# Layer norms on rows of tokens in a two-block forward pass, and products formed with tokens on partitions

## The chip, the cores and the metric

One core of one Trainium2 chip (trn2) runs the program. The metric is the device time of one execution in microseconds (us). PE is the matmul engine (TensorE), PEld its weight loads, DVE is VectorE, ACT is ScalarE, POOL is GpSimd, SP is SyncE.

## The reference

x is 256 tokens of 1024 features, all float32. Two blocks follow each other.

```
first block
  h = x + hybrid_mixer(rms_norm(x))
  h = h + peer_ffn(rms_norm(h))          # wq -> keys -> top 16 of 128x128 experts; 16384 experts in all
                                         # a = gelu(u @ down.T) * gates;   out = a @ up
  y = rms_norm(h, final_norm)
second block, ALPHA = 4 ** 0.25
  mix = conformer_conv(y)                # pw1, GLU, 31-tap causal conv, layer norm, SiLU, @ pw2 + b_pw2
  x = layer_norm(ALPHA * y + mix)                                             # mix0
  x = layer_norm(ALPHA * x + grouped_moe(x, experts of layer 0))              # ffn0
  mix = diff_attention(x, k, v)          # ... @ w_o;   k, v, q from the same x (kvq)
  x = layer_norm(ALPHA * x + mix)                                             # mix1
  out = layer_norm(ALPHA * x + grouped_moe(x, experts of layer 1))            # ffn1
layer_norm(x, g, b) = (x - mean) * rsqrt(mean((x - mean)^2) + 1e-5) * g + b   # over the 1024 features
grouped_moe: 16 experts in 4 groups; each token takes the best group and the best 2 experts in it;
             out = sum over its experts of gate * (silu(x @ w_gate) * (x @ w_up)) @ w_down
```

## The kernel before, in words

**Layout.** Activations lie with features on the 128 partitions: `h[p, k, t]` is feature 128 k + p of token t, k from 0 to 7. Every weight matrix is streamed in halves of 128 x 1024 float32 (512 KB, one "chunk" below), 812 in all, by SP through a ring of six slots. ScalarE copies a chunk to its rounded high part (`split_hi`, L503 to L509), DVE subtracts that from the original to get the low part (`split_lo`, L511 to L515), and `three` (L711) forms each product as high x high, high x low, low x high (L713, L714, L715). x has its own two halves, `xh` and `xl`. A slot of the ring is free when the low part is made (in the first block when PE has used the chunk); the high part's buffer, three and later four chunks deep, when PE has used it. So per chunk the order is SP, ACT, DVE, PE, each waiting on semaphores; each engine runs its own list of instructions strictly in the order written.

**`project`** (L717) makes two feature tiles per unit: a 128x128 piece of the weight is stationary and 256 tokens of x move, 24 matmuls of 256 columns per chunk. `project_rows` and the v part of `kvq_half` do it the other way round.

**`up`** (`accumulate`, L938) is half of the first block's expert part: 64 units of two chunks, 128 experts a chunk. The activations `act` of those experts (256 tokens) move against eight 128x128 pieces of the chunk, three products each, into banks 4 to 7, which collect over the whole stage. `residual` (L2025) then adds the banks to h.

**Final norm and `pw1`.** The squares of h go to PE, which sums them over partitions with a matrix of 1/1024 (`averaged`, L752; 256 columns); ScalarE takes the root, DVE the reciprocal (`rms_apply`, L1726), then h is scaled and split. POOL waits for the end of this norm before it loads `in_lam` and `in_slots` (L679, L680); DVE waits for both before `lam`, and ScalarE for `lam` before it makes the diagonals of the convolution. `pw1` follows; DVE does 19 of the 31 taps and bounds that stage.

**Layer norms** `conv`, `mix0`, `ffn0`, `mix1`, `ffn1`: `pre` = ALPHA h + product is made per pair of feature tiles, `moments` sums `pre` and its squares with the same 1/1024 matrix, `layer_norm` (DVE L2096, ACT L1498) computes mean square, variance, root, reciprocal, centres, scales and applies g and b per pair. `keep_busy` (L745) fills PE's waits with matmuls of zeros.

**`experts(layer)`** (PE L1037, ACT L1586, DVE L2139). Router logits from h, the transposes of h to tokens on partitions (`flipped_half`), DVE's ranking into groups and places, then the gather: matmuls of the transposed h with a 0/1 matrix `pick_t` give `gxh`, `gxl`, five slots of 128 tokens. Their first slot is copied to `xh`, `xl` (L1606, L2233) and the first gate (`up_`, four chunks) starts. `one_pass` does one group's four experts; the passes 0 to 2 run in a loop, 3 behind it, and a fifth only if a group has over 128 tokens (with the inputs used it isn't taken: 812 chunks are loaded). The pass's result is split into `yh`, `yl` (L1582, L2288). The return multiplies them with `pick_s` over five slots, 8 x 10 matmuls of 256 columns, features on partitions (L1122); the unused fifth slot is zeroed by POOL. In the branch without a fifth pass DVE raises `lo_ready` only behind the last `yl`, and SP's loads for `kvq` wait for that.

## Time and profile before

| | |
|---|---|
| median of 3 runs | 2266.93 us (2263.85 to 2272.97) |
| profiled execution, its own time | 2268.28 us |
| its span, first to last instruction | 2266.5 us |
| mean granted TensorE clock | 0.969 |
| PE busy in the span | 2160.7 us (95%), 14694 matmuls |
| DVE, ACT busy | 1601.6 us (71%), 1303.5 us (58%) |
| weights loaded | 812 chunks of 512 KB, 4.4 us each from issue to landing (median) |

Busy time of PE counts matmuls that wait in the pipe as well, and their ends are modelled, so the distance between the starts of two matmuls is the better measure of their price. A granted clock of 1.00 is 2.4 GHz, of 0.50 1.2 GHz; a window's PEclk is the mean over it. In a timeline row the two first numbers are start and length in us, `x8` after the shapes merges eight instructions, and the bracket gives the engine's idle time before it and what ended it.

### The profile page before, as it was taken

The page shows a single profiled execution, that of the slowest core. Times are in us where ns is not written, and L with a number is a line of the kernel's source. Part 1 is how long each engine was busy: PE and PEld are TensorE (multiplying, and loading weights), DVE is VectorE, ACT ScalarE, POOL GpSimd, SP SyncE. Part 2 cuts the span into 40 slices and gives each one's busy share as a digit, 9 for nine tenths or more (in the row PEclk, how much of TensorE's full clock was granted, in tenths as well). Part 3 has the DMA queues.
Part 4 walks back from the last instruction along what each step waited for, and adds up shares of the span by engine and source line. Part 5 has one row for each costly group of instructions (what it writes and reads, how often), then busy time and mean ns, then how long its engine had stood idle before and what let it go on. Part 6 is the DMA issues. An engine that isn't in the chain of part 4 may idle for free.

```text
span 2266.5 us, 40286 instructions
## 1 busy us (share of the span) xinstructions
PE 2160.7 (95%) x14694; PEld 1985.4 (88%) x14694; DVE 1601.6 (71%) x2315; ACT 1303.5 (58%) x1986; POOL 17.9 (1%) x38
## 2 busy tenths in 40 slices
PE   7999998999999999999999898999998989999996
PEld 7999977999999999999999797788887878788885
DVE  4665465689977886555555695699996654799994
ACT  4334444444567775444444554588885663587873
POOL 1000000000000000000000000000000000000000
PEclk8999999999999999999999999899999998899998
DMA  5444514555544445555555331299996431599992
GB/s 197 164 163 168 176 38 149 177 177 181 180 159 140 140 133 169 181 185 181 181 184 181 114 112 38 99 370 369 364 362 253 131 112 38 185 369 368 366 364 91
DMA packets 119078, 436.92 MB, mean 193 GB/s; under 512 B 13418, under 2 KB 13461, under 8 KB 118320
## 3 DMA queue, kind: packets, MB, share of 16 engines
q1 hardware_dynamic: 117072, 426.82, 53.6%
q0 software_dynamic: 1888, 8.49, 1.2%
q8 instruction: 79, 1.29, 0.2%
q14 instruction: 39, 0.32, 0.1%
HBM read 431.59 MB, written 3.67 MB: 192 GB/s over the span
## 4 chain that ended last, share of the span: by engine, by line
PE 87%; DVE 8%; ACT 3%; issue 1%; DMA 1%; POOL 0%; DVEq 0%; SPq 0%; ACTq 0%; POOLq 0%
PE bank L713 25%; PE bank L714 25%; PE bank L715 25%; PE bank L912 3%; DVE pre_t L2088 2%; PE bank L755 2%; PE bank L1093 1%; DVE wl L515 1%; PE bank L853 1%; PE bank L829 1%; PE bank L1005 1%; DMA rbias<-in_rbias 0%; PE bank L1122 0%; PE bank L1165 0%; ACT wh L509 0%
## 5 line engine op out<-in xcount | busy, mean ns | idle before, releaser
L509 ACT ACTIVATE wh<-ring 128x1024 fp32r<-128x1024 f32 x812 | 856.3, 1059 | 585.1 <-PE bank L715 558.1
L713 PE MATMUL bank<-xh,wh 128*128 128x256 f32 x3232 | 929.6, 288 | 26.9 <-DVE xl L555 18.5
L714 PE MATMUL bank<-xl,wh 128*128 128x256 f32 x3232 | 918.2, 284 | 0.0
L715 PE MATMUL bank<-xh,lows 128*128 128x256 f32 x2848 | 808.7, 284 | 0.0
L515 DVE TENSOR_TENSOR lows<-ring,wh 128x1024 fp32r<-128x1024 f32 x372 | 454.2, 1224 | 333.7 <-ACT wh L509 332.5
L713 PEld LDWEIGHTS bank<-xh,wh 128*128 128x128 f32 x3232 | 624.0, 193 | 35.1 <-issue 26.9
L714 PEld LDWEIGHTS bank<-xl,wh 128*128 128x128 f32 x3232 | 624.2, 193 | 2.5 <-issue 2.4
L515 DVE TENSOR_TENSOR wl<-ring,wh 128x1024 fp32r<-128x1024 f32 x440 | 529.5, 1223 | 97.3 <-ACT wh L509 91.9
L715 PEld LDWEIGHTS bank<-xh,lows 128*128 128x128 f32 x2848 | 549.4, 193 | 0.0
L713 PE MATMUL bank<-wh,xh 128*128 128x512 f32 (+1 forms) x672 | 253.9, 378 | 9.7 <-issue 6.1
L715 PE MATMUL bank<-wh,xl 128*128 128x512 f32 (+1 forms) x672 | 249.3, 371 | 0.0
L714 PE MATMUL bank<-wl,xh 128*128 128x512 f32 (+1 forms) x576 | 222.3, 386 | 0.0
L713 PEld LDWEIGHTS bank<-wh,xh 128*128 128x128 f32 x672 | 128.6, 191 | 33.5 <-issue 10.9
L715 PEld LDWEIGHTS bank<-wh,xl 128*128 128x128 f32 x672 | 128.6, 191 | 23.7
L714 PEld LDWEIGHTS bank<-wl,xh 128*128 128x128 f32 x576 | 110.3, 192 | 21.9
L715 PE MATMUL bank<-xh,wl 128*128 128x256 f32 x384 | 109.4, 285 | 0.0
L713 PE MATMUL bank<-wh 128*128 128x512 f32 x256 | 102.8, 401 | 5.3 <-DVE wh L2260 5.3
L714 PE MATMUL bank<-wl,wh 128*128 128x512 f32 x256 | 102.3, 400 | 0.0
L715 PE MATMUL bank<-wh 128*128 128x512 f32 x256 | 102.1, 399 | 0.0
L715 PEld LDWEIGHTS bank<-xh,wl 128*128 128x128 f32 x384 | 74.5, 194 | 0.0
L1987 DVE TENSOR_TENSOR h<-const,slot_t 128x512 f32<-128x512 f32 x86 | 57.9, 687 | 12.9 <-PE bank L912 12.8
L713 PEld LDWEIGHTS bank<-wh 128*128 128x128 f32 x256 | 48.7, 190 | 17.6 <-DVE wh L2260 5.7
(295 smaller groups left out, 2084.8 us busy)
## 6 DMA issues: line engine op xcount, KB each, us to landing
ring<-in_weights SPq DMA_DIRECT2D x812, 512.0 KB, 4.4
bias_rows<-big POOLq DMA_DIRECT2D x1, 1536.0 KB, 6.3
h<-in_x POOLq DMA_DIRECT2D x1, 1024.0 KB, 8.2
big<-in_keys POOLq DMA_DIRECT2D x1, 1024.0 KB, 6.6
kept_h<-h POOLq DMA_DIRECT2D x1, 1024.0 KB, 10.4
h<-kept_h POOLq DMA_DIRECT2D x1, 1024.0 KB, 5.0
att_t<-bias_rows POOLq DMA_DIRECT2D x8, 128.0 KB, 2.3
out<-h SPq DMA_DIRECT2D x1, 1024.0 KB, 3.9
```

What stands on the lines that cost most here:

```text
L509: nc.scalar.activation(hi, ring[:, x % RING, :], ACT.Copy).then_inc(hi_ready, 1)
L515: nc.vector.tensor_tensor(lo, ring[:, x % RING, :], hi.bitcast(F32), ALU.subtract)\
L713: nc.tensor.matmul(out, w[0], x[0], start=start, stop=False, **kw)
L714: nc.tensor.matmul(out, w[0], x[1], start=False, stop=False, **kw)
L715: return nc.tensor.matmul(out, w[1], x[0], start=False, stop=stop, **kw)
L755: last = nc.tensor.matmul(out[:, 0:T], ones_d[:, :], src[:, k, :], start=(k == 0), stop=(k == DT - 1))
L829: last = nc.tensor.matmul(out, qk[row:row + HD, ft, qt * P:(qt + 1) * P], qk[row:row + HD, 12 + ft, 0:n], start=True, stop=True)
L853: last = nc.tensor.matmul(bank[tb[i % 2][1]][:, T:T + P], v1[:, kt, at:at + P], pt1[:, i % 2, n * P:(n + 1) * P], start=(n == 0), stop=(n ...
L912: last = nc.tensor.matmul(spread_bank(g)[:, :, tk], b[:, tk, :], a[:, tk, :], start=True, stop=True)
L1005: last = nc.tensor.transpose(bank[2][:, f * P:(f + 1) * P], hid[:, f * P:(f + 1) * P], ident)
L1987: vx.tensor_tensor(onehots(g)[c], C("iota").unsqueeze(1).broadcast_to([P, GROUP, P]), slot_t[:, c, g * GROUP:(g + 1) * GROUP].unsqueeze(2) ...
L2088: vx.scalar_tensor_tensor(pre[:, k, :], glu[:, k, i:i + T], V("w_dw", i * 8 + k), pre[:, k, :], ALU.mult, ALU.add).then_inc(dve_step, 1)
```

## The change

- `up`: the 128 x 128 activations (experts by tokens) are stationary and 512 features of the chunk move: 12 matmuls of 512 columns per chunk, one bank for each half of the features of each half of the tokens. For the addition, h is turned to tokens on partitions during `wq` (`turn_h`), kept in DRAM and read back.
- Final norm: on rows of tokens; the sum of squares comes with the activation, and the scaling happens in the matmuls that turn the rows back (a diagonal of the scales moves).
- `pw2` and `w_o` are formed with tokens on partitions (`project_wide`, another order of the same weights), into banks that already hold ALPHA h (`clear_rows`, `add_rows`).
- `mix0`, `mix1`, `ffn0`, `ffn1`: statistics over the row by DVE's `bn_stats` and `bn_aggr`, normalised rows, turned back with `turn_rows`, g and b then applied per feature (`row_features`). `ffn1` stays in rows and is stored as tokens in four pieces, with g and b broadcast (`last_gb`).
- The first gate reads `gxh`, `gxl` directly; ACT and DVE split two more chunks ahead of the copy to `xh`, `xl`.
- The return gives tokens on partitions into banks with ALPHA h in them: 32 matmuls of 512 columns, the fifth slot only in its branch. DVE raises `lo_ready` ahead of the last `yl`.
- Logits come before the transposes for the gather; their sigmoid is one instruction; tables of ScalarE are loaded early by a one-element activation (`load_table`).

```diff
 def accumulate(x, src, turns=0, final=False):
-    for n in range(DT):
-        last = three(bank[4 + n // 2][:, n % 2 * T:n % 2 * T + T],
-                     [v[:, n * P:(n + 1) * P] for v in w], src,
-                     False, final and n % 2 == 1, skip_group_check=True)
+    for n in range(2 * TT):
+        tt, c = divmod(n, 2)
+        last = three(bank[4 + n][:, :], [v[:, tt * P:(tt + 1) * P] for v in src],
+                     [v[:, c * HALF:(c + 1) * HALF] for v in w],
+                     False, final, skip_group_check=True)
+        if final and n < 3:
+            last.then_inc(up_bank, 1)
...
 for j in range(8):
     project("wq", j, "ffn")
+    if j < 4:
+        turn_h(j)
...
-            power("final", sq2, bank[3])
-            keep_busy(12)
+            keep_busy(14, 3)
+            for q in range(4):
+                for k in (2 * q, 2 * q + 1):
+                    for tt in range(TT):
+                        pe.wait_ge(row_scaled, tt + 1)
+                        last = nc.tensor.matmul(bank[4 + q][:, k % 2 * T + tt * P:k % 2 * T + (tt + 1) * P],
+                                                x_tok[:, tt, k * P:(k + 1) * P], scales[:, tt, :],
+                                                start=True, stop=True)
+                last.then_inc(final_t, 1)
...
+            def project_wide(name, split):
+                for n in range(8):
+                    c, kp = divmod(n, 4)
+                    w = [v.rearrange("p (k n) -> p k n", k=2) for v in arrived(2 * C0[name] + n)]
+                    for tt in range(TT):
+                        for k in (2 * kp, 2 * kp + 1):
+                            if n < 4 and tt == 0:
+                                split_in(split, k, DT)
+                            last = three(MIX[tt][c][:, :], [v[:, k, tt * P:(tt + 1) * P] for v in (xh, xl)],
+                                         [v[:, k % 2, :] for v in w], False, k == DT - 1,
+                                         skip_group_check=True)
+                        if kp == 3 and tt == 0:
+                            last.then_inc(row_bank, 1)
+                    last.then_inc(half_done, 1)
+
+            def turn_rows(name, tt):
+                banks, x = MIX if name.startswith("mix") else FFN, rows_in(name)
+                for c in range(2):
+                    pe.wait_ge(row_b if c else row_a, 2 * ROWS[name] + tt + 1)
+                    for k in range(4):
+                        at = (4 * c + k) * P
+                        last = nc.tensor.transpose(banks[tt][c][:, k * P:(k + 1) * P], x[:, tt, at:at + P], ident)
+                    last.then_inc(row_t, 1)
...
-            keep_busy(16)
-            for j in range(4):
-                project("pw2", j, "silu")
+            clear_rows(MIX)
+            for tt in range(TT):
+                for c in range(2):
+                    add_rows(MIX[tt][c], h_biased, ident, tt, c)
+            keep_busy(8, 5)
+            project_wide("pw2", "silu")
...
-                pe.wait_ge(xg_ready, 5 * layer + 1)
-                up_(layer, 0, 0, 0, -4)
+                up_(layer, 0, 0, 0, -4, (gxh, gxl))
+                pe.wait_ge(xg_ready, 5 * layer + 1)
...
-                for n in range(DT):
-                    out = bank[[6, 7, 0, 1][n // 2]][:, n % 2 * T:n % 2 * T + T]
-                    for i in range(5):
-                        for c, v in enumerate((yh, yl)):
-                            last = nc.tensor.matmul(out, v[:, i, n * P:(n + 1) * P], pick_s[:, i, :],
-                                                    start=(i + c == 0), stop=(i + c == 5))
+                for tt in range(TT):
+                    for c in range(2):
+                        add_rows(FFN[tt][c], h, alpha_i[:, :], tt, c)
+                    for i in range(4):
+                        if tt == 0 and i == 0:
+                            pe.wait_ge(y_done, 5 * layer + 4)
+                        if tt == 0 and i == 3:
+                            pe.wait_ge(y_done, 5 * (layer + 1) + 1)
+                        for c in range(2):
+                            last = back(i, tt, c, stop=(i == 3))
+                            if i == 3:
+                                last.then_inc(row_bank, 1)
...
+            def mix_rows(layer):                      # DVE
+                name = f"mix{layer}"
+                row_sums(name, 0, 0)
+                row_sums(name, 1, 0)
+                for tt in range(TT):
+                    row_sums(name, tt, 1)
+                    row_moments(tt)
+                    row_scales(name, tt)
+                for tt in range(TT):
+                    row_features(name, tt, "ln_mix_g", "ln_mix_b", 8 * layer)
...
+            def mix_rows(layer):                      # ACT
+                name = f"mix{layer}"
+                for tt in range(TT):
+                    row_scales(name, tt)
+                load_table(ACT.Sigmoid)
+                for tt in range(TT):
+                    row_features(name, tt, "ln_mix_g", "ln_mix_b", 8 * layer)
...
+            for q in range(4):                        # ACT, final norm, behind the four pairs of xh
+                sc.wait_ge(x_ready, 4 * SPLITS["final"] + q + 1)
+                for k in (2 * q, 2 * q + 1):
+                    ins = act_(h[:, k, :], bank[4 + q][:, k % 2 * T:k % 2 * T + T], ACT.Copy,
+                               scale=V("final_norm", k))
+                ins.then_inc(normed, 1)
...
-                    ve.wait_ge(y_done, 5 * layer + 5) # DVE, branch without a fifth pass
-                    ve.sem_inc(lo_ready, PASS)
+                    ve.wait_ge(lo_ready, 2 * C0[f"moe{layer}"] + 4 * PASS)
+                    ve.sem_inc(lo_ready, PASS)
+                    y_low(3)
+                    ve.wait_ge(y_done, 5 * layer + 5)
```

`clear_rows` is four matmuls of zeros with 512 columns, `add_rows` four matmuls of 128 columns for each of the four banks. `row_scales` is, per half of the tokens, one root on ACT, a reciprocal and a shift on DVE, and then half the features scaled by each of the two.

## Rows read from the trace of the kernel before

**Rows 1.** The page's section 4, by engine.
```profile
PE 87%; DVE 8%; ACT 3%; issue 1%; DMA 1%; POOL 0%; DVEq 0%; SPq 0%; ACTq 0%; POOLq 0%
```

**Rows 2.** Windows; columns: us, busy of each engine, PEclk, DMA share, GB/s.
```profile
884.00:1253.00 369.00, 368.89 (x3072) 368.69 (x3072) 195.86 (x192) 168.24 (x191) 0.00 (x0) 1.00 0.54 181
...
1898.50:1919.20 20.70, 19.27 (x94) 16.09 (x93) 7.73 (x11) 8.52 (x16) 1.84 (x2) 0.81 0.00 1
2232.70:2266.50 33.80, 18.02 (x113) 16.78 (x112) 11.11 (x16) 10.04 (x17) 0.00 (x0) 0.79 0.08 32
```

**Rows 3.** Timeline in `up`; columns: start us, us, engine, line, operation, count.
```profile
1224.84 0.28 PE L714 MATMUL bank<-xl,wh 128*128 128x256 f32 x1
...
1224.96 0.28 PE L715 MATMUL bank<-xh,lows 128*128 128x256 f32 x1
```

**Rows 4.** Timeline in the first expert pass, PE alone.
```profile
1502.64 0.40 PE L713 MATMUL bank<-wh,xh 128*128 128x512 f32 x1
...
1504.97 0.40 PE L714 MATMUL bank<-wl,xh 128*128 128x512 f32 x1
```

**Rows 5.** Timeline around the final norm of the first block.
```profile
1255.29 1.28 DVE L2029 TENSOR_TENSOR h<-h,bank 128x512 f32<-128x512 f32 x2
...
1268.12 0.35 PE L713 MATMUL bank<-xh,wh 128*128 128x256 f32 x1 [2.16 <-DVE xl L555]
...
1270.45 0.54 POOL L679 DMA_DIRECT2D norm_t<-in_lam  x1 [393.37 <-DVE h L1732]
...
1275.11 0.23 DVE L2058 TENSOR_TENSOR norm_t<-norm_t 128x64 f32<-128x64 f32 x1 [3.56 <-DMA slot_t<-in_slots]
```

**Rows 6.** Timeline at the start of `pw2`, and a window inside it.
```profile
1377.23 0.36 PE L713 MATMUL bank<-xh,wh 128*128 128x256 f32 x1 [2.47 <-DVE xl L555]
...
1381.58 0.58 PE L713 MATMUL bank<-xh,wh 128*128 128x256 f32 x1
...
1387.00:1398.00 11.00, 11.00 (x96) 11.00 (x95) 4.88 (x5) 4.63 (x7) 0.00 (x0) 1.00 0.53 182
```

**Rows 7.** Timeline of norm mix0 and its table load.
```profile
1404.16 0.84 ACT L1521 ACTIVATE norm_t<-bank,vec 128x256 f32<-128x256 f32 x2 [4.81 <-PE bank L715]
...
1423.37 1.28 ACT L1592 ACT_TABLE_LOAD   x1
...
1424.67 0.26 ACT L1592 ACTIVATE small<-bank 128x16 f32<-128x16 f32 x2
...
1424.96 0.19 DVE L2149 TENSOR_TENSOR small<-small,rbias 128x32 f32<-128x32 f32 x1 [6.19 <-ACT small L1592]
```

**Rows 8.** Timeline between the gather and the first gate of the experts.
```profile
1453.43 1.06 ACT L1606 ACTIVATE xh<-gxh 128x1024 fp32r<-128x1024 f32 x1
...
1455.49 0.47 PE L713 MATMUL bank<-wh,xh 128*128 128x512 f32 x1 [3.06 <-issue]
```

**Rows 9.** Timeline of the experts' return and norm ffn0.
```profile
1736.26 1.08 ACT L1582 ACTIVATE yh<-bank 128x512 fp32r<-128x512 f32 x2 [8.87 <-PE bank L715]
...
1739.89 0.38 PE L1122 MATMUL bank<-wh,yh 128*128 128x256 f32 x1 [3.67 <-DVEq L2309]
...
1765.50 0.55 PE L713 MATMUL bank<-wh,xh 128*128 128x256 f32 x1 [3.59 <-DVE xl L555]
```

**Rows 10.** Timeline ahead of `w_o`.
```profile
1871.37 3.04 PE L1210 MATMUL bank<-const,norm_t 128*128 128x128 f32 x13 [3.51 <-DVE norm_t L2368]
```

**Rows 11.** Timeline of the end.
```profile
2232.79 1.08 ACT L1582 ACTIVATE yh<-bank 128x512 fp32r<-128x512 f32 x2 [8.79 <-PE bank L715]
...
2262.23 0.35 SPq L641 DMA_DIRECT2D out<-h  x1
```

**Rows 12.** Timeline, prices of 128-column work.
```profile
1276.06 4.20 ACT L1483 ACTIVATE att_t<-const,vec 128x128 f32<-128x128 f32 x14
...
1501.50 0.60 PE L1005 MATMUL bank<-const,pre_t 128*128 128x128 f32 x4
1501.86 0.48 PE L713 MATMUL bank<-wh,xh 128*128 128x512 f32 x1
```

More of the change, by code:

```diff
@@ L97 @@
 UNIT_BANKS = 3
-_unit_counts = [(n, k) for n, k in _counts if n not in ("up", "moe0", "moe1")]
+_unit_counts = [(n, k) for n, k in _counts if n not in ("up", "pw2", "moe0", "w_o", "moe1")]
 U0, _n = {}, 0
@@ L981, in one_pass @@
+            for unit in range(U0["pw1"] + 5, U0["pw1"] + 8):
+                evacuated(pe, unit)
+            pe.wait_ge(biased_h, 1)
+            clear_rows(MIX)
[4 more added lines that the diff above has]
+            project_wide("pw2", "silu")
             def one_pass(layer, p, more):
@@ L1037, in experts @@
             def experts(layer):
-                def flipped_half(half):
-                    for tt in range(TT):
+                n = 2 * ROWS[f"mix{layer}"]
+                turn_rows(f"mix{layer}", 0)
+                keep_busy(4, 3)
+                turn_rows(f"mix{layer}", 1)
+                for tt in range(TT):
+                    for k in range(DT):
+                        if k % 4 == 0:
+                            pe.wait_ge(row_h_b if k else row_h_a, n + tt + 1)
+                        last = nc.tensor.matmul(bank[3][:, tt * NE:(tt + 1) * NE],
+                                                h[:, k, tt * P:(tt + 1) * P], router[:, k, :],
+                                                start=(k == 0), stop=(k == DT - 1))
+                last.then_inc(logits, 1)
+                for tt in range(TT):
+                    for half in range(2):
                         for k in range(4):
@@ L1103, in experts, with back @@
                 one_pass(layer, 3, False)
+                pe.wait_ge(picks_ready, layer + 1)
+                def back(i, tt, c, stop=False):
+                    for v in (yh, yl):
+                        last = nc.tensor.matmul(FFN[tt][c][:, :], pick_s[:, i, tt * P:(tt + 1) * P],
+                                                v[:, i, c * HALF:(c + 1) * HALF], start=False,
+                                                stop=stop and v is yl, skip_group_check=True)
+                    return last
                 fifth = pe.value_load(flags[0:1, 0:1], min_val=0, max_val=1)
@@ L1205, in _ @@
                 tile_step(i)
+            for unit in range(U0["kvq"] + 9, U0["kvq"] + 12):
+                evacuated(pe, unit)
+            clear_rows(MIX)
+            for tt in range(TT):
+                for c in range(2):
+                    add_rows(MIX[tt][c], h, alpha_i[:, :], tt, c)
             for hd in range(HEADS):
@@ L1213, in _ @@
                     last.then_inc(sub_t, 1)
-            for j in range(4):
-                project("w_o", j, "at_out")
-            moments("mix1")
-            keep_busy(16)
+            project_wide("w_o", "at_out")
             experts(1)
-            moments("ffn1")
         @block.scalar
@@ L1524, in _ @@
-                free(ins, U0["pw2"] + j)
             def gated_(layer, p, e, at):
@@ L2481 @@
     got = r.results[0]["out"]
[L2482 removed]
+    return got.transpose(1, 0, 2).reshape(1, T, D)
```

397 lines of the change are left out of this document (289 added, 108 removed).

## The prediction

> **What bounds the kernel now.** I read the page first, then the windows by stage, then the timeline of each place that the diff touches. Section 4 of the page says that PE makes 87% of the chain that ended last [rows 1]: a change pays where it shortens PE's own work, or where it shortens a stretch in which PE waits for a norm. The windows tell the two apart [rows 2]. In the `up` stage PE is busy for 368.89 of 369.00 us with 3072 matmuls, at full clock: a pure PE stage, 0.1201 us a matmul. Between `w_o` and the second routing PE also reads as busy, but with sums of squares, `keep_busy` and half-idle waits; those 20.7 us are the norm's latency. The last window, 33.8 us, is the experts' return, a norm and the store.
>
> The profiled execution took 2268.28 us with a span of 2266.5, so 1.8 us lie around the span; it is 1.35 us above the median of 2266.93. I work against 2268.28 and keep that offset.
>
> **Step 1, `wq` stage: h is turned.** Added: 16 transposes of 128 columns on PE, in four groups, four ACT copies, and a wait of POOL before the store of h. Four such transposes start at 1501.50 and the next matmul at 1501.86, so 0.09 us each, and a change of form costs about 0.1 us more at each side [rows 12]: 16 x 0.11 + 4 x 0.1 = +2.2 us, since PE bounds the stage. Bounds +1.5 and +3.9 (0.24 each, as under the low clock [rows 10]). The ACT copies (0.54 us each, as the two of [rows 9]) lie beside PE's 5.8 us per unit. POOL's store of h waits for the fourth copy, many units before ScalarE first asks for it; nothing else is queued on POOL.
>
> **Step 2, `up`.** 128 chunks each go from 24 matmuls of 256 columns to 12 of 512. The first start 0.12 us apart [rows 3]. The expert stage issues the 512-column form, tokens stationary and weights moving, ten matmuls in 2.33 us, 0.233 each [rows 4]. So a chunk goes from 24 x 0.120 = 2.88 to 12 x 0.233 = 2.80 us, and the stage from 368.9 to 1536 x 0.2333 = 358.4: -10.5 us. Bounds: if 512 columns cost twice 256, 0; if the second 256 columns cost only their streaming at 2.4 GHz (0.107), 0.227 each, -20.7. I take the row of the same form. ACT and DVE are busy 168.2 and 195.9 us in this window [rows 2], 1.3 and 1.5 us a chunk, and stay below 2.8.
> The same two rows differ by 0.113 us for 256 columns more, so most of the pair is streaming and some 7 ns are fixed. The Trainium skill ("TensorE: Matmul & The Clock Gate", section "Wait — 56ns, not 53.3ns?") puts the fixed part of a warm matmul at about 2.5 ns over its columns at 2.4 GHz; as an estimate by that page the stage would gain 128 x 12 x 2.5 ns = 3.8 us, and the sum would be 2210. The trace's 0.120 and 0.233 are both above what the page gives (0.109 and 0.216), so I go by the rows.
>
> **Step 3, final norm.** Not everything starts earlier: DVE has the fourth split of the coming weights ahead of the additions, now as before, so they still begin at 1255.29 [rows 5]. Removed: 16 matmuls of column sums, the square root and reciprocal of 256 columns. Added: two scales, 16 matmuls of 128 columns, and ACT and DVE each go over eight 128x256 tiles, ACT then a second time for h. Squares end at about 1259.2 (0.2 more each for their sums), table and root 1260.8, scales 1261.5, first pair of xh and xl at 1264.3; `pw1` starts at about 1264.4 instead of 1268.12. But that is not what the next stage hangs on: POOL loads `in_lam` and `in_slots` after the norm is done (1270.45) and DVE goes on only at 1275.11, ahead of ScalarE's diagonals and all of the DVE-bound convolution. "Done" is now ScalarE's second pass: four pairs of xh to 1265.8, four of h to about 1269.1. So 4 us earlier on PE become -1.3 us (bounds 0 and -3).
>
> **Step 4, `pw2`.** 192 matmuls at 0.118 (11.00 us hold 96, with three still in flight at the start [rows 6]) become 96 at 0.233, equal. But a pair of x now feeds a whole chunk of 2.8 us instead of 0.7, so the waits for xl that ran from 1377.23 to 1381.58 [rows 6] are covered after the first, and the 24 additions of h and clears fill part of PE's idle time just before. 1377.2 + 22.4 = 1399.6 at full clock, against 1403.9; PE had the low clock for some us here and may again: -3 us (-1 to -4.4). The eight activations for `h_biased` fall where ScalarE waits for the convolution, at 0.4 us each.
>
> **Step 5, norm mix0.** Before, from the end of `pw2` (ACT's last copy starts at 1404.16) to the first routing operation on DVE at 1424.96 [rows 7], about 21.0 us. After, counted from the last matmul of `pw2`: token half 0 is complete 1.4 us earlier, so its statistics (two of 512 columns; no row shows them, 0.3 to 1.0 us each, I take 0.65 as for other 512-column DVE work, 0.64 in [rows 5]), root, reciprocal and shift are over by +0.5 and its scaled rows by +1.2; half 1 follows on DVE: +1.9 statistics, +2.8 shift, +3.6 rows. PE turns them back by about +4.5. ScalarE then loads the sigmoid table (1.28), to +4.8, and makes eight 128x128 tiles at 0.30 [rows 12] to +7.2; DVE's eight of the same size start earlier. Router matmuls of half 1 end at +8.7, the sigmoid starts at +9.0, routing at +9.4. 21.0 - 9.4 = -11.6 us (-9 to -13; the ends are 0.3 and 1.0 for the statistics and either clock). PE's 16 transposes of h for the gather now follow the logits; they hide behind DVE's ranking chain, which was on the path already.
> The table load took 1.28 us and the activation behind it started at once (1423.37, 1424.67) [rows 7]. The Trainium skill ("ScalarE: Activation LUTs", section "What ACT_TABLE_LOAD costs") adds a drain of about 1.38 us to each switch; by it steps 5 and 9 would lose 2.8 us together and the sum be 2206. The row shows no drain behind the load, so I leave it out.
>
> **Step 6, first gate.** It reads the gathered tokens where they are. Before, PE started it at 1455.49, behind ACT's copy at 1453.43 and DVE's [rows 8]. Now it can start at 1453.5, -2.0. The copies go behind the splits of two chunks, which wait for PE to free theirs: they end at about 1459.4, gate at 1459.1, so `up` starts at 1459.5 and not 1461.1: -1.6 us (0 to -2). The expert passes behind are PE's own pace and only shift.
>
> **Step 7, return and ffn0.** Before: last expert matmul 1735.9, yh copies 1736.26, PE's 80 return matmuls from 1739.89, `kvq` from 1765.50 [rows 9], whose first chunk of 24 at the low clock (0.22 each) is over at 1770.8. After: PE goes on after its branch at about 1737.5 with clears, additions of h and 12 of 32 return matmuls while yh and yl are made; all matmuls are over at 1747.6. ScalarE needs a table and four splits (1.0 us each) until 1744.0, DVE its four (1.2 each) until 1745.7 (the weights have been loaded earlier, as DVE frees the ring before the last y), so DVE starts the statistics at 1745.7 and is the bound: half 0 rows 1748.7, half 1 rows 1752.0, features and xl of half 0 at 1753.6, of half 1 at 1755.3, first chunk over at 1756.8 at full clock, 14 us earlier. With one period of low clock as before, 1.7 less: -12.5 us (-10 to -14.5).
>
> **Step 8, `w_o`.** Clears and 16 additions of alpha h stand before the transposes on PE, which waits there 3.51 us for DVE at the low clock [rows 10]. At that clock they take 4 x 0.43 + 16 x 0.21 = 5.1 us, 1.6 more than the wait; x is then waited for less. +0.6 us (-1.3 to +2.5).
>
> **Step 9, norm mix1.** The same as step 5, from 20.7 [rows 2] to 9.4: -11.3 us (-9 to -12.7).
>
> **Step 10, second first gate.** As step 6, and this one ran at the low clock: without its 2 us gap part of that may go. -2.0 us (0 to -4).
>
> **Step 11, the end.** Before: yh at 2232.79, store issued 2262.23 [rows 11], end 2266.5. After: branch, clears, additions and returns bring token half 0 at +6.8 and half 1 at +11.3 (from 2232.8); DVE's statistics, two subtractions and two outputs of half 1 take 1.3 + 0.3 + 1.3 + 0.2 + 1.2 to +15.7; the last store is 256 KB and not 1 MB, +2.9 with the tail: 2251.5 against 2266.5, less 1 for the low clock: -14 us (-11 to -16).
>
> **Sum.** 2.2 - 10.5 - 1.3 - 3 - 11.6 - 1.6 - 12.5 + 0.6 - 11.3 - 2 - 14 = -65.0; 2268.3 - 65.0 = 2203.3, forecast 2203. All ends together give 2178 and 2235.
>
> **Rivals.**
> A. A 512-column matmul in `up` costs what two of 256 do (0.24). For: in `pw2` and later 256 columns cost 0.118, so the price moves with the stage. Against: [rows 4] under twice the DMA load. 2203 + 10 = 2213. Chance 0.12; the skill's estimate above lies on this side.
> B. PE falls to 1.2 GHz in the new norms and stays there at the start of what follows, because its work between is sparser: about 4 us at each of five norms or returns, 2223. For: the clock of 0.81 and 0.79 in two windows of [rows 2] and 0.22 us a matmul at the start of `kvq` in step 7. Against: the gaps get shorter. Chance 0.13.
> C. The second 256 columns stream at 2.4 GHz: 2193. Chance 0.10.
> D. Slower than before: PE's clock falls within `up` with the new form. At 0.427 instead of 0.233 a matmul it loses 0.194; the other gains and this one, 65 us, are gone after 335 of 1536 matmuls, 22% of the stage, and the whole stage would give 2500. Against: the same form kept the clock for 280 us in the expert passes. Chance 0.03.
> Forecast 0.62.
>
> **Numbers.** 2203; range 2188 to 2222, which takes in A and C and most of B. A measurement tells from no change what is over 0.5%, 11 us. Faster 0.95, same 0.02, slower 0.03.
>
> **What would show it.** `up` matmuls 0.233 apart and the stage near 358 us (step 2); the DVE wait behind `in_slots` only about 1 us earlier against the end of `up` (3); 9 to 10 us from the last `pw2` or `w_o` matmul to the first routing operation (5, 9); no gap between gather and gate (6, 10); DVE's statistics of ffn0 right behind the fourth split (7); 19 us from the last yh to the end (11). Wrong would be: `up` at 0.24, a norm with 15 us, or a low clock in `up`.

## The result and the profile after

| | before | after |
|---|---|---|
| median of 4 runs, us | 2267.84 (2263.85 to 2272.97) | 2205.41 (2204.61 to 2207.61) |
| profiled execution, span, us | 2266.5 | 2202.8 |
| mean granted clock of PE in it | 0.969 | 0.976 |

The ratio is 0.9725, 95% interval 0.9709 to 0.9740: 62.4 us less. The forecast was 2203. A total so close says little about its terms, so I laid the two profiled executions side by side, with the same events as borders (starts of matmuls in both timelines). The fourth column is what the prediction's step gave.

| Step and borders | before | after | change | forecast |
|---|---|---|---|---|
| to the first projection | 27.9 | 30.3 | +2.4 | none |
| 1 `wq`, to the first `down` matmul | 60.3 | 62.0 | +1.7 | +2.2 |
| 2 `up` | 368.7 | 348.3 | -20.4 | -10.5 |
| 3 end of `up` to the last matmul of the convolution | 106.6 | 108.0 | +1.5 | -1.3 |
| 4 from there to the end of `pw2` | 44.6 | 40.4 | -4.2 | -3 |
| 5 mix0, to the first routing operation | 21.0 | 13.9 | -7.1 | -11.6 |
| 6 routing, gather, first gate | 47.7 | 46.1 | -1.5 | -1.6 |
| 7 last expert matmul to a fixed place in `kvq` | 51.6 | 41.7 | -9.9 | -12.5 |
| 8 end of attention to the end of `w_o` | 31.0 | 30.0 | -1.0 | +0.6 |
| 9 mix1 | 20.7 | 11.8 | -8.9 | -11.3 |
| 10 routing, gather, second first gate | 50.0 | 47.8 | -2.3 | -2.0 |
| 11 last expert matmul to the end | 34.1 | 20.4 | -13.8 | -14 |

`down`, the expert passes behind their first gate, and attention are equal within 0.1 us, and about -0.4 lies between the first two lines; together -63.8, against a difference of 63.7 in the spans. The +2.4 of the first line is a low-clock stretch that began earlier in this execution: eleven more executions of kernels that begin like one of these two reached that point between 27.1 and 30.9 us. The steps that missed most are 2, which gave twice its gain, and 3, 5, 7 and 9, which gave less; that they cancel is luck.

The steps are read from one execution of each kernel. A second profiled execution of the kernel after (`changed_again` below, span 2204.6 us) agreed in mix0 (13.9) and at the end (20.3), but its mix1 took 13.8 us and not 11.8, at a lower granted clock than the 0.88 shown below:

```profile
1859.70:1873.53 13.83, 10.39 (x55) 9.24 (x55) 5.63 (x16) 6.40 (x15) 0.00 (x0) 0.75 0.01 1
```

It also took 131.8 us and not 129.8 from the first matmul of `kvq` to the end of `w_o`. So a step with low clock in it is known to some 2 us. Step 9 would be -6.9 by that execution, and nothing can be read from the -1.0 of step 8.

Windows of the kernel after, to be held against [rows 2]; columns are us, busy us of each engine with its instructions, granted clock, DMA share, GB/s:

```profile
887.90:1236.20 348.30, 348.30 (x1537) 288.31 (x1538) 195.74 (x192) 168.65 (x191) 0.00 (x0) 1.00 0.58 192
1384.60:1398.60 14.00, 10.56 (x55) 9.37 (x55) 5.65 (x17) 6.45 (x15) 0.54 (x1) 0.72 0.21 75
1859.70:1871.50 11.80, 8.36 (x55) 7.21 (x55) 5.63 (x16) 6.41 (x15) 0.00 (x0) 0.88 0.01 1
2182.70:2202.80 20.10, 12.39 (x69) 9.98 (x68) 10.09 (x18) 3.16 (x6) 0.00 (x0) 0.93 0.16 54
```

`up` is still a pure PE stage at full clock, now 1536 matmuls at 0.2267 us. The two norms are no longer filled with column sums; their clock is 0.72 and 0.88.

**Final norm (step 3).** Timeline of the kernel after, the lines that answer to [rows 5]; in brackets the idle time before an instruction and what ended it:

```profile
1238.67 2.47 DVE L2277 TENSOR_TENSOR norm_t<-h,bank 128x512 f32<-128x512 f32 x4
1244.13 5.44 PE L1044 MATMUL bank<-norm_t 128*128 128x128 f32 x32 [4.75 <-DVE norm_t L2285]
1250.33 3.03 ACT L1648 ACTIVATE h<-bank,vec 128x256 f32<-128x256 f32 x8
1253.66 0.54 POOL L743 DMA_DIRECT2D norm_t<-in_lam  x1 [372.76 <-ACT h L1648]
...
1266.25 0.55 PE L777 MATMUL bank<-xh,wh 128*128 128x256 f32 x1 [5.38 <-DVE wl L536]
```

The additions follow the end of `up` by 2.5 us, and `pw1` starts 13.1 us behind that end and not 15.3; the forecast had it earlier too, at 11.6. DVE waits 6.75 us for the slot numbers that POOL asked for at 1254.19, and goes on at 1258.11, 21.9 us behind the end of `up` (22.3 before). The last line is what the prediction lacked: PE, done early with its first four chunks (96 matmuls), now waits 5.38 us where it waited 1.35 in the kernel before:

```profile
1283.26 0.36 PE L713 MATMUL bank<-xh,wh 128*128 128x256 f32 x1 [1.35 <-DVE wl L515]
```

**Norm mix0 (step 5).** Timeline of the kernel after, to be held against [rows 7]:

```profile
1383.45 0.70 DVE L2375 BATCH_NORM_STATS2 small<-bank 128x6 f32<-128x512 f32 x1 [6.22 <-PE bank L779]
...
1385.88 0.69 DVE L2375 BATCH_NORM_STATS2 small<-bank 128x6 f32<-128x512 f32 x1
...
1388.36 1.28 ACT L1699 ACT_TABLE_LOAD   x1
1388.40 1.09 PE L1102 MATMUL bank<-const,norm_t 128*128 128x128 f32 x8 [0.46 <-ACT norm_t L1712]
...
1389.76 2.89 ACT L1720 ACTIVATE h<-bank,vec 128x128 f32<-128x128 f32 x8
1391.31 7.01 PE L1182 MATMUL bank<-router,h 128*128 128x16 f32 x32 [1.82 <-ACT h L1720]
...
1398.35 0.20 ACT L1802 ACTIVATE small<-bank 128x32 f32<-128x32 f32 x1 [5.70 <-PE bank L1182]
1398.58 0.19 DVE L2429 TENSOR_TENSOR small<-small,rbias 128x32 f32<-128x32 f32 x1 [7.66 <-ACT small L1802]
```

Up to the turned rows everything is on time: the last matmul of `pw2` ends at about 1384.65, and the second half is turned back by 1389.5, +4.8 where +4.5 was forecast. Then PE waits 1.82 us for ScalarE, which loads a table first, and the whole router stands behind that wait. It is 16 calls in the code and 32 matmuls in the trace: each of these products of two float32 operands stands there as two. The trace of the kernel before has them doubled as well, 64 for the 32 calls of both layers. In mix0 the 32 take 6.9 us, at 0.213 each. One window inside them in mix0 and two in mix1 give the price at either clock:

```profile
1391.30:1398.20 6.90, 6.89 (x33) 6.90 (x34) 0.00 (x0) 1.35 (x4) 0.54 (x1) 0.50 0.42 152
1866.30:1868.70 2.40, 2.34 (x21) 2.34 (x22) 0.00 (x0) 1.41 (x5) 0.00 (x0) 1.00 0.00 0
1868.80:1871.20 2.40, 2.40 (x13) 2.40 (x13) 0.00 (x0) 0.00 (x0) 0.00 (x0) 0.50 0.00 0
```

**Return and ffn0 (step 7).** Timeline of the kernel after, against [rows 9]:

```profile
1710.84 0.38 PE L1069 MATMUL bank<-zeros 128*128 128x512 bf16 x1 [2.55 <-PEq L1261]
1718.59 0.70 DVE L2375 BATCH_NORM_STATS2 small<-bank 128x6 f32<-128x512 f32 x1 [1.53 <-PE bank L1243]
1724.10 0.70 DVE L2375 BATCH_NORM_STATS2 small<-bank 128x6 f32<-128x512 f32 x1 [2.41 <-PE bank L1243]
1729.95 0.36 PE L777 MATMUL bank<-wh,xh 128*128 128x256 f32 x1 [0.91 <-DVE xl L2607]
```

Both halves' statistics wait for PE and not for DVE's splits.

### The profile page after: what moved, and what is told of

Same layout as the page of the kernel before. It is cut to its first block and busy times, and to the rows that moved or that the text cites. A ratio compares the mean times of both kernels' runs of the same rounds, so it can differ in the third digit from the quotient of the medians.

```text
span 2202.8 us, 36763 instructions
## 1 busy us (share of the span) xinstructions
PE 2112.6 (96%) x12918; PEld 1876.2 (85%) x12918; DVE 1593.2 (72%) x2335; ACT 1295.9 (59%) x1991; POOL 14.7 (1%) x35
## 5 line engine op out<-in xcount | busy, mean ns | idle before, releaser
L777 PE MATMUL bank<-xh,wh 128*128 128x256 f32 x2080 | 602.3, 290 | 24.2 <-DVE xl L588 13.1
L778 PE MATMUL bank<-xl,wh 128*128 128x256 f32 x2080 | 591.9, 285 | 0.0
L779 PE MATMUL bank<-xh,lows 128*128 128x256 f32 x1824 | 519.5, 285 | 0.0
L777 PE MATMUL bank<-wh,xh 128*128 128x512 f32 (+1 forms) x1232 | 469.8, 381 | 3.9 <-DVE xl L2515 1.3
L779 PE MATMUL bank<-wh,xl 128*128 128x512 f32 (+1 forms) x1232 | 465.3, 378 | 0.0
L777 PEld LDWEIGHTS bank<-xh,wh 128*128 128x128 f32 x2080 | 402.7, 194 | 29.6 <-issue 23.3
L778 PEld LDWEIGHTS bank<-xl,wh 128*128 128x128 f32 x2080 | 402.7, 194 | 2.5 <-issue 2.4
L779 PEld LDWEIGHTS bank<-xh,lows 128*128 128x128 f32 x1824 | 353.4, 194 | 0.0
L778 PE MATMUL bank<-lows,xh 128*128 128x512 f32 (+1 forms) x608 | 226.3, 372 | 0.0
L778 PEld LDWEIGHTS bank<-lows,xh 128*128 128x128 f32 x608 | 114.5, 188 | 20.4 <-issue 0.5
L777 PE MATMUL bank<-wh 128*128 128x512 f32 x256 | 102.6, 401 | 5.3 <-DVE wh L2542 5.3
```

Of the source, the lines that this page charges most:

```text
L777: nc.tensor.matmul(out, w[0], x[0], start=start, stop=False, **kw)
L778: nc.tensor.matmul(out, w[0], x[1], start=False, stop=False, **kw)
L779: return nc.tensor.matmul(out, w[1], x[0], start=False, stop=stop, **kw)
```

## The experiments

Most kernels were run once with a profile and are read by their stages; the three under "Together" were timed in 5 rounds. The total of one execution says little: nine executions of the kernel after took 2203.99 to 2210.91 us, and the stretch from the first projection to `up`, whose work is the same in all kernels made from it, took 857.2 to 861.0 us.

**The form of `up` by itself.** In the kernel before, `accumulate` alone is changed:

```
-    for n in range(DT):            # 24 matmuls of 256 columns, weights stationary
+    for n in range(2 * TT):        # 12 matmuls of 512 columns, tokens stationary
```

> The kernel before with one part of the change alone: each chunk of `up` is 12 matmuls of 512 columns with tokens stationary. Nothing around it follows, so h behind it is in the wrong order and what it leads to is not the reference's; only the stage is read. My theory after seeing the changed kernel: the form alone makes the whole gain of the stage, 0.2267 us a matmul, 348.3 us instead of 368.7 (-20.4). The rival, the step as I forecast it: the form itself costs 0.2333 a matmul and the stage is 358.4 us; the other 10 us came from something else that changed around the stage.

Window over the stage:

```profile
884.80:1233.10 348.30, 348.28 (x1536) 288.21 (x1536) 195.59 (x192) 168.64 (x191) 0.00 (x0) 1.00 0.58 192
```

The same 348.3 us: the form makes the whole 20.4, and nothing around the stage takes part. The whole execution took 2242.95 us, 26.1 less than the kernel before beside it; what lies behind the stage works on rows in the wrong order there and is not read.

**Early loads.**

```
-            norm_is_done(pool, "final")
-            pool.dma_start(lamp[:, 0, :], t_lam...)
+            pool.wait_ge(gated, GROUPS_T)
+            pool.dma_start(root[:, :], t_lam...)
             pool.dma_start(slot_no, t_slots)
```

> The changed kernel, but POOL issues the loads of lambda and of the slot numbers when the last gate of `down` is done, into tiles that are free there, instead of after the final norm. Theory: behind the final norm the convolution hangs on DVE's wait of 6.75 us for these loads, then on its chain for lambda, ScalarE's exponential and the 16 diagonals. Without the wait ScalarE's diagonals start about 4.5 us earlier, DVE's first split of `pw1` too, and since DVE then bounds the convolution the stretch from the last matmul of `up` to the last matmul of the convolution goes from 108.0 to 103 or 104 us. Rival 1: PE's low clock at the start of `pw1` is what the stage waits for; then it gains under 2 us. Rival 2: ScalarE's second pass for h hides it; 0.

The end of `up` to the end of the convolution took 102.6 us and not 108.0 (-5.4), a little more than expected. Timeline:

```profile
1253.38 0.21 DVE L2297 TENSOR_TENSOR norm_t<-root 128x64 f32<-128x64 f32 x1
1255.49 1.28 ACT L1652 ACT_TABLE_LOAD   x1
1256.79 0.20 ACT L1652 ACTIVATE small<-small 128x2 f32<-128x2 f32 x1
1256.89 4.78 ACT L1657 ACTIVATE att_t<-const,vec 128x128 f32<-128x128 f32 x16
```

DVE goes on right behind its last xl, 15.8 us after the end of `up` instead of 21.9, and ScalarE's diagonals follow its exponential at once. So the loads were what the convolution hung on, as the prediction had read from [rows 5].

**Late table load.**

```
                 for tt in range(TT):
                     row_scales(name, tt)
-                load_table(ACT.Sigmoid)
                 for tt in range(TT):
                     row_features(name, tt, "ln_mix_g", "ln_mix_b", 8 * layer)
+                load_table(ACT.Sigmoid)
```

> The changed kernel, with ScalarE's table load for the sigmoid behind the eight tiles of h in mix0 and mix1 and not in front of them. Theory: the load of 1.28 us stands on the path in front of the router (PE waits 1.82 us for ScalarE's first tiles) and now lies beside the 32 router matmuls: from the last matmul of the projection to the first routing operation mix0 goes from 13.9 to 12.6 us and mix1 from 11.8 to 10.5. Rival: the load only moves behind the router and stands in front of the sigmoid; no change, or 0.3 us worse.

mix0 took 10.9 us (-3.0) and mix1 10.9 (-0.9); the stretches from routing to the gate behind them went from 28.4 and 30.1 to 26.9 and 26.9. Timeline:

```profile
1392.76 5.45 PE L1182 MATMUL bank<-router,h 128*128 128x16 f32 x32 [0.30 <-ACT h L1720]
1394.12 1.28 ACT L1699 ACT_TABLE_LOAD   x1
1398.25 0.20 ACT L1802 ACTIVATE small<-bank 128x32 f32<-128x32 f32 x1 [2.63 <-PE bank L1182]
```

PE's wait for ScalarE fell from 1.82 to 0.30 us and the load is over 2.6 us before ScalarE is wanted again: on the path it had cost 1.5. The rest of mix0's gain is half the router back at full clock. With the clock in it, the gain shows best in norm and gather together, from the last matmul of the projection to the first gate: 37.7 to 38.1 us in six places with the late table load (this kernel and the last two kernels below, two layers each), 39.9 to 43.8 us in twelve without it and without fillers. The shorter gather by itself proves less: 26.9 us came without the late load too, in the first layer of the kernel with the early loads. The Trainium skill ("ScalarE: Activation LUTs", section "What ACT_TABLE_LOAD costs") adds a drain to each load. Here the last tile of h ends at 1394.10 and the load starts at 1394.12, and ScalarE's next instruction starts at 1395.41: no drain shows on either side.

**Fillers on PE.** Two kernels add `keep_busy` in the mix norms: eight ahead of the router alone, and, with the late table load, six ahead of each half's turned rows.

```
+                keep_busy(8, 3)        # filled_norms: behind turn_rows(.., 1)

+                keep_busy(6, 3)        # late_filled: ahead of turn_rows(.., 0)
                 turn_rows(f"mix{layer}", 0)
-                keep_busy(4, 3)
+                keep_busy(6, 3)
```

> The changed kernel with eight more filler matmuls of 512 columns on PE between the turned rows of the second token half and the router, in mix0 and mix1. Theory: the router ran at 0.213 us a matmul in mix0 and for its last third in mix1 because PE fell to the low clock after the sparse stretch in front of it; filled, the 32 matmuls stay at 0.111: mix0 goes from 13.9 to about 10.6 us, mix1 from 11.8 to 10.8. Rival: the fillers do not keep the clock (in the kernel before the norms had 16 to 20 of them and still showed it); at 0.43 us each they end 1.5 us after ScalarE's tiles, and mix0 and mix1 take 1 to 2 us more.

> The changed kernel with the sigmoid's table load behind the tiles of h (as in the run before) and with PE's fillers where PE still idles then: six ahead of the first turned rows (1.3 us idle) and six, not four, ahead of the second. Theory: low clock in the router comes from these gaps; filled, all 32 router matmuls run at 0.111 us, and from the last matmul of the projection to the first routing operation mix0 and mix1 take 9.4 to 9.8 us, which is what I had forecast for them, against 11.1 with the late table load alone. Rival: the fillers (bf16, zero) do not hold the clock; 11 us again, or up to 1 us more where they end late.

| us | after | late table | eight fillers | late table, six and six |
|---|---|---|---|---|
| mix0 | 13.9 | 10.9 | 11.2 | 9.9 |
| routing to gate | 28.4 | 26.9 | 28.7 | 28.5 |
| mix1 | 11.8 | 10.9 | 10.9 | 9.2 |
| routing to gate | 30.1 | 26.9 | 28.4 | 30.1 |
| last expert matmul to the end | 20.4 | 21.1 | 23.9 | 24.5 |

With the late table load too, the norms did get near the 9.4 that I had forecast, once PE idled less in them. But the gathers behind them ran at the low clock for longer: norm and gather together took 38.4 and 39.2 us, more than in any of the six places with the late load alone. The eight fillers by themselves gave 39.9 and 39.4, at or below the shortest of the twelve places without either edit, so there they did not do harm. Windows from the routing to the second gate, first with the late load alone, then with the fillers too (two kernels, one fence each):

```profile
1869.60:1896.40 26.80, 23.25 (x130) 19.11 (x128) 22.08 (x76) 13.65 (x32) 0.00 (x0) 0.88 0.13 44
```

```profile
1868.40:1898.50 30.10, 25.03 (x130) 20.55 (x128) 22.34 (x76) 13.32 (x32) 0.00 (x0) 0.83 0.13 41
```

The same 130 matmuls, at 0.88 and at 0.83. That fillers cause the low stretch further on is not shown: it is one execution each, and the last kernel below, which has no fillers, had a mix0 of 9.6 us and 28.5 behind it. What these places agree on is that norms of 9.2 to 9.9 us came with gathers of 28.5 to 30.1, and none with one of 26.9.

The totals, 2205.54 and 2205.91 us against 2198.72 with the late table load alone, hold another loss. At the end PE sat idle for 2.58 and 3.25 us behind the last expert matmul, where it waited 0.30 us in the kernel after and 0.57 with the late table load alone; the return matmuls behind that gap ran at full clock. The trace names no releaser for it, and its cause stays open.

**Additions ahead of the branch, and half of the return.**

```
+                clear_rows(FFN, [(0, 0), (0, 1)])      # adds_first: ahead of value_load(flags)
+                for c in range(2):
+                    add_rows(FFN[0][c], h, alpha_i[:, :], 0, c)

-                    for v in (yh, yl):                 # return_hi
+                    for v in (yh,):
```

> The changed kernel; of the experts' return, PE clears the two banks of token half 0 and adds alpha h to them in front of its branch on the fifth group, not behind it. Theory: where my step for ffn0 fell short (12.5 forecast, 9.9 measured), PE and not DVE sets the pace: it waits 2.55 us for its own branch, and clears, additions and return matmuls then take 13.5 us. With 2 clears and 8 additions (1.3 us at full clock, up to 2.6 at the low one) moved into the branch's wait, the stretch from the last expert matmul to `kvq` goes from 22.1 to 20 or 21 us and the one to the end from 20.4 to about 19. Rival 1: the branch waits for PE to drain, so what is put in front of it only delays it; no change. Rival 2: DVE's fourth split of the weights sets the start of the statistics, as forecast; no change in ffn0, but the gain at the end.

> The changed kernel, with the experts' return of the high parts alone: 16 of the 32 return matmuls (those of yl) are left out in each layer, so the outputs lack the low parts. Theory: PE sets the pace of the return in ffn0, where I had forecast DVE's splits as the bound. Eight matmuls of 0.2333 us go from each half, so the statistics of half 0 start about 1.5 us earlier or where DVE's split ends, those of half 1 3.5 to 3.7 us earlier; from the last expert matmul to `kvq` 18.5 to 19 us instead of 22.1, and to the end 17 instead of 20.4. Rival, the step as forecast: DVE is the bound from its fourth split on; then `kvq` starts at most 1 us earlier, and only the end gains.

The first one lost: 23.1 us to `kvq` instead of 22.1, and 27.1 to the end instead of 20.4. Timeline of its end:

```profile
2188.78 1.95 PE L1078 MATMUL bank<-alpha_i,h 128*128 128x128 f32 x16
2192.93 0.38 PE L1071 MATMUL bank<-zeros 128*128 128x512 bf16 x1 [2.21 <-PEq L1268]
2195.77 0.58 PE L1071 MATMUL bank<-zeros 128*128 128x512 bf16 x1 [2.46 <-issue]
```

PE comes back from its branch 2.2 us after its last addition, and in ffn0 3.68 us after. In the kernel after it had waited 2.55 us in ffn0 and only 0.30 at the end, so at the end there was nothing to hide work in, which I had overlooked. Rival 1 holds so far: the branch is not hidden by what stands ahead of it. That nothing would change does not hold. Why its wait goes from 0.30 to 2.21, and what the second gap of 2.46 us is, no wait in the trace tells; both stay open. The two kernels with fillers have such a gap in the same place. The low clock behind them (0.43 a return matmul) made up the rest.

The second gave 17.8 us to `kvq` instead of 22.1 (-4.2) and 17.3 to the end (-3.1). Its statistics of half 0 start without a wait, behind DVE's fourth split, and those of half 1 at 12.1 us behind the last expert matmul instead of 16.2. So PE was the bound in both halves, by 1.5 us in the first; DVE's splits, my bound, stand right behind it.

**The tile that x is read from.**

```
+                one_pass(layer, 0, True, (gxh, gxl))     # gather_tile: up_(..., src)
-                with pe.Fori(0, 3) as p:
+                with pe.Fori(1, 3) as p:
                     one_pass(layer, p, True)
```

> The changed kernel; in the first of the four expert passes PE reads the gathered tokens where they are (as the first gate does), and in the three others the copy as before. The open point: 512-column matmuls run at 0.2267 us in `up` and at the end of the first gate, and at 0.2333 in the passes. Theory: it depends on the pair of tiles that a matmul reads; then the 168 matmuls of the first pass that read gathered tokens come at 0.2267, 1.1 us less a layer, and the passes behind stay at 0.2333. Rival: it belongs to the stage (ScalarE, VectorE and the weights' DMA are busier in the passes), and the first pass stays at 0.2333; nothing gained.

Two places of the same execution, the first in pass 0, the second in pass 1; the first column is the start:

```profile
1438.17 0.39 PE L777 MATMUL bank<-wh,gxh 128*128 128x512 f32 x1
1438.39 0.39 PE L778 MATMUL bank<-wl,gxh 128*128 128x512 f32 x1
1438.62 0.39 PE L779 MATMUL bank<-wh,gxl 128*128 128x512 f32 x1
1438.85 0.39 PE L777 MATMUL bank<-wh,gxh 128*128 128x512 f32 x1
...
1515.15 0.39 PE L777 MATMUL bank<-wh,xh 128*128 128x512 f32 x1
1515.38 0.39 PE L778 MATMUL bank<-wl,xh 128*128 128x512 f32 x1
1515.61 0.39 PE L779 MATMUL bank<-wh,xl 128*128 128x512 f32 x1
1515.85 0.39 PE L777 MATMUL bank<-wh,xh 128*128 128x512 f32 x1
```

Three matmuls in 0.68 us from the gather's tile, three in 0.70 from the copy, with the same weights' tiles and the same form. The same place in the kernel after gives the control: from one set of transposes to the next, with 48 gate and up matmuls and 24 of `down` between them, the first pass took 16.95 us here and 17.24 there, the later passes 17.24 in both. So the stage is not what sets the rate. It goes with the tile that is read. The gather's tile also has rows of 640 tokens where the copy has 256; whether its place or its row length matters was not separated. From the first gate to the last expert matmul it took 280.4 and 279.6 us against 280.9 twice, where 1.1 less was expected.

**Together.** Early loads and the late table load in one kernel, with the kernel after beside it:

> The changed kernel with both edits that helped by themselves: the loads of lambda and the slot numbers issued before the final norm, and the sigmoid's table load behind the tiles of h. Theory: the first takes 5.4 us between `up` and the end of the convolution, the second 4.7 us in mix0 with the gather behind it and 4.1 in mix1 with its gather; they touch different stretches, so 2205.4 - 14 = about 2191 us. Rival: part of what a norm gained was the low clock falling somewhere else in that run; then only the 5.4 and the two table loads of 1.3 stay: 2197 us.

> The changed kernel as it is, beside the run before, so that the two stand on the same chip. Expected 2205.4 us as before, ratio to the kernel before 0.9725.

2196.38 us (2190.34 to 2199.36), ratio 0.9682 (0.9666 to 0.9698), against 2205.38 and 0.9723 (0.9705 to 0.9742). That is 9 us less: the rival's 2197 and not my 2191. The profiled execution, at 2190.34 the fastest of the five, has all that the two kernels had by themselves: 143.2 us from the end of `up` to the end of `pw2` against 148.3 in the profiled execution beside it, 37.8 and 37.7 in norm and gather against 42.3 and 43.8. The other four had a granted clock of 0.975 to 0.979 and it had 0.980. What the edits take out without the clock, 5.4 and twice 1.3, is 8 us as an estimate; where the other executions lost the rest was not profiled.

Then the same kernel with the gather's tile in all passes:

```
-    act_(xh[:, :, 0:P], gxh[:, :, bass.ds(p * P + P, P)], ACT.Copy)
+    act_(gxh[:, :, 0:P], gxh[:, :, bass.ds(p * P + P, P)], ACT.Copy)     # low part alike
-    last = three(bank[which][:, :], [v[:, 2 * i + k, 0:P] for v in src or (xh, xl)],
+    last = three(bank[which][:, :], [v[:, 2 * i + k, 0:P] for v in (gxh, gxl)],
```

> The kernel with the two edits that helped (early loads, late table load), and in all four expert passes of both layers the gate and up matmuls read their tokens in the gather's tile: the next group is copied to the front of that tile and not to the other one, and the copy ahead of the first pass goes. Theory: in the first pass alone, matmuls that read the gather's tile came at 0.2267 us and those that read the copy at 0.2333, so it is the pair of tiles that sets the pitch: 1536 matmuls, of which 48 had it already, times 6.7 ns are 9.9 us, less what each group needs to settle (some six matmuls of 24): passes of 279.4 and 279.4 us become 275 and 275, median 2196.4 - 8 = about 2188 us. Rival: in the later passes the pitch is kept up by the other engines and the weights' DMA, and stays at 0.233: 2196 us.

2183.79 us (2181.75 to 2187.55), ratio 0.9633 (0.9618 to 0.9649). By the ratios to the kernel before, which ran beside each, that is 11 us less than without it and 20 less than the kernel after; 8 were expected. Windows between the first and the last transposes of the second layer's passes, and over the last 24 expert matmuls behind them, first without this edit, then with it (two kernels, one fence each):

```profile
1905.90:2158.70 252.80, 252.80 (x1117) 203.97 (x1116) 234.93 (x215) 204.12 (x215) 0.00 (x0) 1.00 0.98 363
2162.10:2167.50 5.40, 5.40 (x24) 4.36 (x24) 0.00 (x0) 0.00 (x0) 0.00 (x0) 1.00 0.01 3
```

```profile
1899.80:2148.70 248.90, 248.90 (x1117) 204.37 (x1116) 234.91 (x216) 203.38 (x216) 0.00 (x0) 1.00 0.98 371
2152.70:2159.70 7.00, 7.00 (x24) 5.53 (x24) 0.00 (x0) 0.00 (x0) 0.00 (x0) 0.77 0.01 2
```

The passes between their first and last transposes took 249.6 and 249.0 us. In every other kernel with the new form it was 252.3 to 253.3, and 252.96 or 252.97 in most. That is 7.7 us for the two layers, about what the rate was expected to give. Another 2.0 us came ahead of the first transposes, 1.6 of them from the copy for which PE no longer waits. But the last 24 expert matmuls ran at a granted clock of 0.76 and 0.77 and gave 3.0 us back, and a wait ahead of them in the second layer 0.7. So from the first gate to the last expert matmul it was 276.5 us in both layers against 279.7 and 279.4: 6.0 us of the 8.6 between the two profiled executions. Most of the other 2.6 lies in ffn0's return, 19.8 us against 22.1, where PE's branch took 1.97 us and not 2.52.

## Why the prediction was right in its total, and where it was not

- **Up (2): the mechanism was right, the price was not.** Fewer matmuls at full clock, none of the other engines in the way. I took 0.2333 from the row of the same form [rows 4]; it was 0.2267, which is rival C's price, and its 20.7 is what came. The step that failed was "I take the row of the same form": that row had another pair of tiles, the same `xh` and `xl` against other weight buffers. That the tile of x sets the rate was shown in the expert passes; that the weight buffers do it in `up` is inferred, as no run changed them there. The estimate by the Trainium skill ("TensorE: Matmul & The Clock Gate", section "Wait — 56ns, not 53.3ns?") was further off still, 3.8 us for 20.4: the fixed part over the columns at 2.4 GHz was 13.3 ns in this stage, nearly the same in both forms, and not 2.5. 1536 matmuls fewer at 13.3 ns each are the 20.4 us.
- **Final norm (3): right about what it hangs on, wrong in sign.** DVE came 0.4 us earlier against the end of `up`, not 1.3: ScalarE's second pass for h ended at 1253.4, 17.2 us behind `up`, at 0.38 us a tile, where I had it at 16.3. The other 1.9 us are a step that I did not have. PE idled 5.38 us behind its first chunks of `pw1`, then ran the next ones at the low clock (1264.6 to 1271.4; in the kernel before 1269.5 to 1272.9), and came to the first taps 2.3 us later against DVE's restart. ScalarE, and DVE behind it, then waited for PE at the three next pairs, 0.8, 0.4 and 0.4 us.
- **pw2 (4): right**, 96 matmuls at 0.233, the waits for x covered: -4.2 for -3, inside its bounds.
- **mix0, mix1 (5, 9): right in their first half, short in the second.** The statistics were 0.70 for 0.65 assumed, the turned rows 0.3 late. The failed term is "router matmuls of half 1 end at +8.7". It counted 8 matmuls a half, where each call makes two, and it took half 0 as done by then, while all had to wait for ScalarE's tiles of half 0, which stand behind the table load (start at +6.7). At full clock that gives +10.2 and routing at about +10.7; the rest, up to 3.2 us in mix0 and 1.1 in mix1 (3.1 in the second execution), is rival B's low clock at 0.213 a matmul. Both steps fell outside their bounds, mix0 with -7.1 (-9 to -13) and mix1 by a hair with -8.9 (-9 to -12.7).
- **Gates (6, 10): right**, -1.5 and -2.3 for -1.6 and -2.0; PE starts 1.02 us behind the last gathered tile, and waits another 0.64 us for the copy ahead of the first pass, so the gap did not quite go.
- **Return and ffn0 (7): the bound was the wrong engine.** I had PE's matmuls over at +11.7; they ended at +16.2. The branch took 2.7 us and not 1.6; my "additions of h" were 16 calls and are 32 matmuls, 1.8 us more; and 3.4 us at the low clock added 1.7.
- **w_o (8): -1.0 for +0.6**, inside its bounds: clears and additions took the 5.1 us of the forecast, though as 32 matmuls at the full clock and not 16 at the low one, but `w_o` itself got 1.3 us shorter, as `pw2` had, since its first chunk no longer waits for x. I had left that term out.
- **End (11): right**, 13.8 for 14.
- **wq (1): right**, +1.7 for +2.2.

So the sum held by luck, because `up` gave 9.9 us more and steps 3, 5, 7 and 9 some 12 us less than their terms. C was the price of `up`; rival B's low clock did come, at 1 to 3 us a place and not 4; A and D are out. Of my marks for "wrong", mix0 at 13.9 us came within 1.1 of one.

## What to carry to other kernels

Price a matmul from a row that has its form and its operands' tiles, and count matmuls in the trace and not calls in the code: a float32 product is two. When a long wait shrinks, list what was queued behind the instruction that you no longer wait for; a 1.3 us table load and two small loads on another queue were on the path only because of where they stood in their engine's list. Look at a gain in a sparse stretch together with the stretch behind it: norms of 9.2 to 9.9 us had gathers of 28.5 to 30.1 us behind them here, and norms of 10.9 had 26.9. And read a second execution of the same kernel before a stage's last 2 us are explained.

## What the runs showed of the hardware

- A 512-column matmul came every 0.2267 us or every 0.2333, and each of the two rates held for hundreds of microseconds; it depended on the tile from which the stationary tokens were read (the copy `xh`, `xl` against weights in the second half's buffers: 0.2333; the same tile against the first half's buffers in `up`: 0.2267; the gather's tile against the second half's: 0.2267 after some six matmuls). Why a pair of tiles is faster is not known; no two kernels here moved a tile's address alone, or changed its row length alone.
- A matmul with 16 moving columns and a 128x128 float32 stationary comes every 0.111 us at the full clock and 0.213 at the low one, as dear as a transpose of 128 columns (0.109), and each float32 product makes two of them.
- PE's wait at the branch behind the expert passes was 1.91 to 3.31 us in ffn0 and 0.30 or 0.31 us at the end in seven executions. With additions queued ahead of it, it was 3.68 and 2.21 us: they did not hide it.
- The statistics of 128x512 from PSUM took 0.70 us, 0.60 apart, and their aggregate 0.21.
